# Norm of the differential heads moved from VectorE to GpSimd

## What was changed

VectorE keeps one operation, the product of OD with the reciprocals, and signals `od_kept`. GpSimd then does squares, sums by seven halvings, the variance, the root and the scaling, each of them waiting for the one before, and signals `od_ready`. At u = 6 PE waits for `od_kept`; it waits for `od_ready` at u = 7, directly ahead of the turn.

```diff
@@ PE, phase 2
                         if u == 6:
-                            pe.wait_ge(s.od_ready, odr.next())
+                            pe.wait_ge(s.od_kept, odk.next())
                             if not first:
                                 route_tile()
                         if u == 7:
                             if not last:
                                 pe.wait_ge(s.q_loaded, ql.next())
                                 scores(q_next, 0, 12)
+                            pe.wait_ge(s.od_ready, odr.next())
                             turn_diff()
@@ VectorE
-            def norm_diff_start():
+            def keep_diff():
                 dve.wait_ge(s.pv_done, pv.value(pv.k + 4))
-                o3, q3 = ob.rearrange("p (h d) -> p h d", h=DH), osq.rearrange("p (h d) -> p h d", h=DH)
-                do(dve.tensor_tensor(o3, OD, bc(rc[:, 0:8:2], DV), ALU.mult))
-                settle()
-                do(dve.tensor_tensor(q3, o3, o3, ALU.mult))
-                settle()
-                do(dve.tensor_reduce(st[:, 0, 12:16], q3, AX.X, ALU.add))
-                settle()
-                dve.tensor_scalar(st[:, 1, 12:16], st[:, 0, 12:16], 1.0 / DV, EPS, ALU.mult, ALU.add).then_inc(s.var_ready, 1)
-
-            def norm_diff_end():
-                dve.wait_ge(s.rstd_ready, rstd.next())
-                o3 = ob.rearrange("p (h d) -> p h d", h=DH)
-                dve.tensor_tensor(o3, o3, bc(st[:, 2, 12:16], DV), ALU.mult).then_inc(s.od_ready, 1)
+                dve.tensor_tensor(ob.rearrange("p (h d) -> p h d", h=DH), OD, bc(rc[:, 0:8:2], DV), ALU.mult).then_inc(s.od_kept, 1)
@@ VectorE, phase 2
                         if u == 4:
-                            norm_diff_start()
-                        if u == 5:
-                            norm_diff_end()
+                            keep_diff()
@@ GpSimd
+            def norm_diff():
+                pool.wait_ge(s.od_kept, odk.next())
+                steady(pool)
+                o3, q3 = ob.rearrange("p (h d) -> p h d", h=DH), osq.rearrange("p (h d) -> p h d", h=DH)
+                do(pool.tensor_tensor(q3, o3, o3, ALU.mult))
+                w = DV // 2
+                while w:
+                    do(pool.tensor_tensor(q3[:, :, 0:w], q3[:, :, 0:w], q3[:, :, w:2 * w], ALU.add))
+                    w //= 2
+                do(pool.tensor_scalar(st[:, 1, 12:16], q3[:, :, 0], 1.0 / DV, EPS, ALU.mult, ALU.add))
+                do(pool.tensor_tensor(st[:, 2, 12:16], st[:, 1, 12:16], cst[:, K_NH:K_NH + 4], ALU.pow))
+                pool.tensor_tensor(o3, o3, st[:, 2, 12:16].unsqueeze(2).broadcast_to([P, DH, DV]),
+                                   ALU.mult).then_inc(s.od_ready, 1)
@@ GpSimd, phase 2
                     if first:
                         pool_windows()
                     else:
                         rsqrt(20, 1)
-                    rsqrt(12, 4)
+                    norm_diff()
```

More of the change, by code:

```diff
@@ L189 @@
         'wt': 4,
-        'lgk': 8},
+        'lgk': 8,
+        'odk': 8},
  'act': {'phase': 20,
@@ L206 @@
  'dve': {'phase': 20,
-         'step': 441,
+         'step': 417,
          'tb': 144,
@@ L210 @@
          'xsq': 16,
-         'rstd': 40,
+         'rstd': 32,
          'kept': 40,
@@ L236 @@
  'pool': {'phase': 20,
-          'step': 13,
-          'var': 40,
+          'step': 93,
+          'var': 32,
+          'odk': 8,
           'inv': 4,
@@ L271 @@
                'om': 2,
-               'lgk': 2},
+               'lgk': 2,
+               'odk': 2},
         'p3': {'ta': 6,
@@ L302 @@
                 'x': 2},
-         'p2': {'step': 30,
+         'p2': {'step': 24,
                 'tb': 18,
@@ L306 @@
                 'xsq': 2,
-                'rstd': 4,
+                'rstd': 2,
                 'bl': 2,
@@ L325 @@
  'pool': {'p1': {'var': 6},
-          'p2': {'var': 2},
+          'p2': {'step': 10, 'var': 1, 'odk': 1},
           'p3': {'ids': 6, 'ya': 6, 'yb': 6, 's0': 3, 's1': 3}},
@@ L498, in program @@
             "scores_ready", "biased", "max_ready", "exp_done", "mixed", "pv_done",
-            "od_ready", "om_ready", "pooled", "inv_loaded", "x_updated", "out_full", "hf_ready",
+            "od_kept", "od_ready", "om_ready", "pooled", "inv_loaded", "x_updated", "out_full", "hf_ready",
             "iota_loaded", "wr_loaded", "wr_scaled", "logits_full", "logits_kept", "weights_loaded", "route_exp", "route_arg", "mask_ready", "rank_full", "nmax_ready",
@@ L675, in _ @@
             wrs, wtl = n.on(s.wr_scaled, "wrs"), n.on(s.weights_loaded, "wt", 16)
-            lgk = n.on(s.logits_kept, "lgk")
+            lgk, odk = n.on(s.logits_kept, "lgk"), n.on(s.od_kept, "odk")
             def evacuated(c, later=0):
@@ L1728, in _ @@
             phase, step = n.on(s.phase_done, "phase"), n.on(s.step_pool, "step")
-            var = n.on(s.var_ready, "var")
+            var, odk = n.on(s.var_ready, "var"), n.on(s.od_kept, "odk")
             inv, idr = n.on(s.inv_loaded, "inv", 16), n.on(s.ids_ready, "ids")
```

## What the kernel has to compute

```python
def _rms_norm(x, g):
    xf = x.astype(jnp.float32)
    y = xf * lax.rsqrt(jnp.mean(xf * xf, axis=-1, keepdims=True) + RMS_EPS)
    return (y * g.astype(jnp.float32)).astype(x.dtype)
...
    for l in range(DEPTH):
        ...
        o_diff = _diff_attention(dq[..., 0, :], dq[..., 1, :], dk[..., 0, :], dk[..., 1, :], dv, lam)
        o_diff = (_rms_norm(o_diff, diff_sub_norm_g[l]) * (1.0 - lam_init)).reshape(b, s, DIFF_WIDTH)
        ...
        x = x + jnp.concatenate([o_diff, o_mla, o_pool], axis=-1) @ w_out[l]
        x = x + _hier_moe(_rms_norm(x, norm2_g[l]), ...)
```

## The kernel as it stood

| | before |
|---|---|
| median of 3 runs | 2302.78 us (2299.72 to 2304.72) |
| profiled execution | 2300.53 us, span 2298.7 us |
| PE busy | 2016.4 us (88%) |
| VectorE (DVE) busy | 1113.5 us (48%) |
| ScalarE (ACT) busy | 526.0 us (23%) |
| GpSimd (POOL) busy | 323.2 us (14%) |

### One profiled run, no edit

The page is one execution under the profiler, slowest core; times in us unless marked ns, Lnnn a source line. Parts: engine busy times, 40 slices in busy tenths (PEclk is TensorE's granted clock), DMA queues, the critical chain, the costliest instruction groups (busy, mean ns, idle before and its releaser), DMA issues.

```text
span 2298.7 us, 34310 instructions
## 1 busy us (share of the span) xinstructions
PE 2016.4 (88%) x12264; PEld 1065.6 (46%) x12264; DVE 1113.5 (48%) x2181; ACT 526.0 (23%) x970; POOL 323.2 (14%) x207
## 2 busy tenths in 40 slices
PE   6989877999999879999498989589999996999991
PEld 3545434666556533333154545256666664333330
DVE  3444436666666542332134444476666665333323
ACT  1111112444343311111011111133444341111110
POOL 0111116000000011121002111340000000111110
PEclk9999977999999989999799999699999998999996
DMA  6101031211111379999721110403211115899995
GB/s 234 46 28 55 27 128 56 92 56 66 62 55 55 156 294 399 393 406 365 263 95 50 75 58 37 156 19 110 70 58 55 63 38 221 334 397 397 387 362 235
DMA packets 90970, 370.83 MB, mean 161 GB/s; under 512 B 14320, under 2 KB 15472, under 8 KB 72432
## 3 DMA queue, kind: packets, MB, share of 16 engines
q1 hardware_dynamic: 72432, 314.49, 36.0%
q0 software_dynamic: 13824, 33.58, 3.8%
q10 hardware_dynamic: 4608, 21.37, 2.3%
HBM read 323.25 MB, written 62.91 MB: 168 GB/s over the span
## 4 chain that ended last, share of the span: by engine, by line
issue 63%; PE 19%; DMA 8%; POOL 7%; DVE 2%; POOLq 1%; SPq 0%; ACT 0%; PEldq 0%; DVEq 0%; ACTq 0%
PE PS L967 11%; DMA work<-h_dram,work 6%; PE PS L983 5%; POOL st L1736 5%; DMA work<-y_dram 1%; POOL wreg L1758 1%; POOL wreg L1747 1%; PE PA L956 1%; POOL put L1759 1%; PE PB L956 1%; DVE work L1653 0%; POOLq L532 0%; DMA y_dram<-work 0%; PE PS L990 0%; DMA q_dram<-work 0%
## 5 line engine op out<-in xcount | busy, mean ns | idle before, releaser
L1736 POOL TENSOR_TENSOR st<-st,cst 128x4 f32<-128x4 f32 (+3 forms) x80 | 149.8, 1873 | 1373.9 <-DVE st L1473 493.7
L967 PE MATMUL PS<-wreg,work 128*32 128x512 f32 x1920 | 284.0, 597 | 0.0
L1261 DVE COPY work<-PB 128x512 f32<-128x512 f32 (+1 forms) x232 | 157.5, 679 | 234.4 <-PE PB L739 107.4
L695 PE MATMUL PS<-wreg 128*128 128x512 f32 (+2 forms) x640 | 241.2, 530 | 2.2 <-ACT wreg L1056 2.2
L876 PE MATMUL PS<-wreg,work 128*128 128x512 f32 x512 | 227.5, 598 | 0.7
L967 PE MATMUL PS<-qreg,work 128*32 128x512 f32 x1152 | 226.0, 594 | 0.0
L1445 DVE CUSTOM_DVE_ANT_0 work<-PS,wreg 128x1024 f32<-128x1024 f32 x128 | 152.6, 1220 | 99.6 <-PE PS L802 97.9
L1124 ACT ACTIVATE work<-work,mn 128x1024 f32<-128x1024 f32 x128 | 146.8, 1147 | 201.5 <-DVE mn L1445 199.7
L695 PE MATMUL PS<-wreg,work 128*128 128x512 f32 (+2 forms) x480 | 184.0, 537 | 0.0
L695 PEld LDWEIGHTS PS<-wreg 128*128 128x128 f32 x640 | 119.8, 192 | 105.2 <-issue 90.4
L967 PEld LDWEIGHTS PS<-wreg,work 128*32 128x32 f32 x1920 | 75.1, 110 | 174.1 <-issue 169.5
(11 more groups left out here) (194 smaller groups left out, 2714.1 us busy)
## 6 DMA issues: line engine op xcount, KB each, us to landing
wreg<-in_w_gate SPq DMA_DIRECT2D x40, 1024.0 KB, 7.6
wreg<-in_w_up SPq DMA_DIRECT2D x40, 1024.0 KB, 11.5
wreg<-in_w_down SPq DMA_DIRECT2D x40, 1024.0 KB, 12.9
qreg<-in_w_gate SPq DMA_DIRECT2D x24, 1024.0 KB, 11.1
qreg<-in_w_up SPq DMA_DIRECT2D x24, 1024.0 KB, 13.8
qreg<-in_w_down SPq DMA_DIRECT2D x24, 1024.0 KB, 13.0
out<-work SPq DMA_DIRECT2D x32, 512.0 KB, 2.6
wreg<-in_alibi SPq DMA_DIRECT2D x16, 1024.0 KB, 5.5
```

Source lines behind the costliest of these rows:

```text
L695: t = pe.matmul(PS[:, c * HALF:c * HALF + w], hT1[odd][:, k, :], win[:, k, c0:c0 + w], start=(k == 0), stop=(k == KD - 1))
L967: m = pe.matmul(GU[rows, :].rearrange("p (m n) -> p m n", m=2), gT[r][:, k, rows], gate_up_of(home(expert_in(t, b), g))[:, :, k, :], start ...
L1261: t = dve.tensor_copy(dst, src)
L1736: pool.tensor_tensor(st[:, 2, c0:c0 + w], st[:, 1, c0:c0 + w], cst[:, K_NH:K_NH + w], ALU.pow).then_inc(s.rstd_ready, 1)
```

## On the chip

The kernel now needs 0.72% less time.

| | before | after |
|---|---|---|
| median | 2302.78 us (5 runs, 2298.89 to 2305.68) | 2285.06 us (5 runs, 2283.69 to 2288.57) |
| span of the profiled execution | 2298.7 us | 2281.9 us |
| VectorE (DVE) busy | 1113.5 us | 1083.2 us |
| GpSimd (POOL) busy | 323.2 us | 399.3 us |

The ratio is 0.9928, with a 95% interval from 0.9914 to 0.9942: the change took 17.7 us off. GpSimd works 76 us more than before, for 30 us less on VectorE, and the kernel is faster all the same.

The account below looks back on a forecast made before the run. PE, busy 88% of the span, was taken to set the pace. A gain of at most 18 us, against a 9.9 us GpSimd chain delaying the turn, was summed to near +3 us: 2306 us, range 2286 to 2330.

Parts of the forecast that it names:

- the gain: In each of 16 tiles PE starts its next product about 1.15 us earlier, once VectorE's copy is freed; at most 18 us.
- where it could be lost: GpSimd chain ahead of PE's turn: up to 8.6 us cost nothing, 9.7 us give back everything.
- I take 9.9 us.: Length taken for the GpSimd norm chain, estimated at 8.0 to 9.8 us before disturbances; turn about 0.2 us later than before.
- an allowance of up to 2 us: Added to the GpSimd chain for short rows of a 3-D pattern and VectorE's work on SBUF beside it.
- the upper price: Squares and scaling on GpSimd: a multiply of 1024 at 3.13 us, nearer 2.9 ns per element; up to 1.85 us each.
- near +3 us: Forecast net change of the whole kernel, from the turn's delays in all tiles; slower had chance 0.45.
- the last tile: Last tile of each layer, no scores ahead of the turn: turn reached about 1 us later than before.
- the prediction's own best case: Chain takes the lower 8.5 us, the turn never waits, kernel near 2286 us; faster by over 0.2% had chance 0.38.

## Review

### Why the prediction was wrong

**The main cause of the result** is where VectorE's norm stood, not how much work it was, together with a GpSimd chain short enough to hide. In each tile squares, sum and variance stood ahead of VectorE's copy of turned weights, and PE waited for that copy. With them gone PE starts its next product 1.93 us after the product out of PSUM in place of 3.01. PE's idle time before this product fell from 24.5 to 7.8 us over the 16 tiles; these 16.7 us are nearly the 17.7 us between the medians. With about the same VectorE time put back at that place, 13.6 us of the gain went away (2298.66 us); put into a gap later in the tile, it cost nothing measurable (2286.00 us).

**Right: the gain.** The prediction had PE start about 1.15 us earlier per tile, at most 18 us in all. It was 1.08 us at that product, 1.1 us per tile, and 17.7 us in all.

**Right: where it could be lost.** The prediction let up to 8.6 us of GpSimd chain be free, since PE needs its result only for a turn late in the tile. The chain took 8.08 us and ended 0.44 us ahead of that turn, so the room was 8.5 us. With two more squarings in the chain it took 10.43 us, and the kernel 2328.58 us, where the kernel before took 2304.37 beside it.

**Wrong: "I take 9.9 us."** This is the step that failed: the length of the GpSimd chain. With the free room of 8.6 us it alone turned a forecast gain of 17 to 18 us into a loss of 3. The chain's own sum in the prediction was 8.0 to 9.8 us, and the 9.9 is its middle of 8.9 and 1.0 more, out of an allowance of up to 2 us for short rows and for VectorE's work beside it. Measured, start to start where another operation follows:

| part of the chain | predicted us | measured us |
|---|---|---|
| squares, 512 elements | 1.2 to 1.85 | 1.22 |
| seven halvings | 3.5 to 4.1 | 4.24 |
| variance | 0.4 | 0.38 |
| root | 1.6 | 1.20 |
| scaling, 512 elements | 1.2 to 1.85 | 1.04 |
| allowance on top | 1.0 of up to 2 | in the rows above |
| chain | 9.9 | 8.08 |

Two readings made it long. The first is the multiply of 64x1024 at 3.13 us, taken as the upper price; by the middles of their ranges squares and scaling were 0.8 us too long, 0.2 of it a gap behind the scaling that nothing follows. The multiplications here took 1.04 us for 512 elements, as the adds of 2078 and 1037 elements suggested; why that one multiply was dearer stays open. The second is counting a disturbance twice, 0.4 us. The root's 1.44 us in the trace before ran from 505.80 to 507.24, beside a VectorE scaling from 506.44 to 507.19, and ended right behind it; with no such scaling beside it, it took 1.02 us, and 1.25 us where a scaling overlapped only its first part (with VectorE's time put back behind the product). So a row used as a base price held some of the disturbance already, and the allowance added it again. The halvings alone took more than their range. The disturbance was real but small: at the adds' prices (1.66 ns per element and 0.38 us per operation) and with the root at 1.02 the chain is 7.4 us by my estimate, and the measured one was 0.7 us longer, all but 0.1 of it two adds that ran beside VectorE scalings.

**A sum that does not come out of its terms.** With the chain at 9.9 us the prediction had the turn 0.2 us later in most tiles and 1 us later in two. That makes 14 x 0.2 and 2 x 1, near +5 us, or +4 with the 0.15 that its own times give, and not "near +3 us". The slip does not decide anything here.

**Wrong, by the same step: the last tile.** The prediction had the turn come about 1 us later than before in the last tile of each layer, where no scores stand ahead of it. The turn did wait 1.07 us for GpSimd there, but it stood 8.86 us after the product where it had stood 9.29 (1911.64 less 1902.35), since the chain was 1.8 us shorter than forecast. So even this tile gained 0.43 us.

**The range** began at 2286 us and the time was 2285.06. Its lower edge was the prediction's own best case, a chain of 8.5 us and no wait. A full success was set at the very edge and came out 0.9 us beyond it.

### What to carry to other kernels

Price a hand-over to a slower engine in two numbers: what the faster engine was holding up at the place it leaves (here a copy that PE waited for), and the room until the result is wanted (here 8.5 us, used to 8.1). Work that stands ahead of the copy PE waits for costs once that copy becomes the last to end: one sum of 0.68 us there cost 5.2 us in 16 tiles, two sums and a small operation 13.6 us, and the same operations in a gap nothing measurable. Before a row is used as a price, look at what ran beside it, and do not add an allowance for a disturbance that the row may already hold; and where one number decides between all of the gain and none, let the range of the forecast reach past the time that all of the gain would give.

### What the runs showed of the hardware

GpSimd and VectorE held each other up on SBUF operands, both ways. A GpSimd add of 128x4 that takes 0.20 us alone took 0.56 us (507.80 to 508.36) beside a VectorE scaling of 128x1024 that ended at 508.30. An add of 128x128 that takes 0.46 us alone took 1.01 us when it started 0.06 us behind such a scaling, and the scaling kept its 0.75 us (with VectorE's time put back behind the product, 507.48 and 507.54). The other way round that scaling, 0.75 us alone, took 0.89 us when a GpSimd multiply of 128x512 was running as it started, and 1.16 us when an add of 128x256 was. In the kernel after, both together cost the chain about 0.6 us (0.36 at the last halving, and 0.23 at the first, which took 0.95 us there and 0.72 to 0.73 in three of the runs). The Trainium skill, "SBUF — State Buffer", section "Who interferes with whom", says that a `tensor_scalar` in a two-port mode takes a port pair that it shares with GpSimd, for the whole instruction, and that the other engine waits. The trace agrees where the scaling started first. Where the GpSimd operation did, the scaling ended 0.54 and 0.55 us behind it, 0.2 us less than its full 0.75. VectorE's reductions from PSUM showed no such stretch (1.21 to 1.23 us with or without GpSimd beside them).

An elementwise multiply on GpSimd took 1.04 us for 512 elements per partition, which is 2.0 ns each, where VectorE took 0.69 us. The add of 2078 elements took 3.65 us, 1.76 ns each. The Trainium skill, "GPSIMD Engine Reference", section "Elementwise — side-by-side cycle accounting", puts a two-input add of 2048 elements at 4497 ns, 2.2 ns each; the trace has a fifth less for nearly that size, and the trace decides here. The sums by halving went down to a floor: 0.95, 0.46, 0.33, 0.26, 0.22 and 0.20 us for 256 down to 8 elements, each with a gap of 0.18 us, so the last four of the seven cost 2.0 us for 60 elements in all, 0.36 us of it the hold-up at the last one.
